# S5 states scanned unit by unit under the projection's weight strips

## The chip, the cores and the metric

One NeuronCore of one Trainium2 chip runs the whole program. The metric is the device time in microseconds; of the runs the median is given. TensorE multiplies matrices, VectorE (DVE), ScalarE (ACT) and GpSimd (POOL) compute elementwise, SyncE (SP) only issues DMAs and waits. Each engine works through its own queue in program order and meets the others at semaphores.

## The reference

Two layers for a prompt of 2048 positions and 8 single-step samples, width 1024. Layer 0 runs a retention branch and an S5 branch side by side, layer 1 is an HGRN2 recurrence. The S5 branch, which the change touches (64 groups of 16 channels, 64 complex states each):

```python
x_re = jnp.einsum('tbgc,gpc->tbgp', ug, bb_re)      # and x_im
# h_t = lb * h_(t-1) + x_t, complex, lb = mag * (cos + i sin)
_, _, h_re, h_im = lax.associative_scan(combine, (a_re, a_im, x_re, x_im), axis=0)
y = jnp.einsum('tbgp,gcp->tbgc', h_re, c_re) - jnp.einsum('tbgp,gcp->tbgc', h_im, c_im)
y = y + d_skip * u
```

## The kernel before

`project_s5` normalises the input, multiplies it by 40 strips of 128 columns of `w_in0`, and runs the S5 recurrence on the side. Everything else (retention, GLU, output projections, layer 1) comes after it, behind a barrier.

**Halves and strips.** The 2048 positions are worked in two halves, `hf` 0 and 1. `prelude(hf)` normalises and transposes the half's tiles into `h_hi` and `h_lo`. Then TensorE does 40 strips: `strip` makes 72 matmuls of 344 columns in half 0 (three blocks) and 48 of 512 in half 1 (two blocks). SyncE loads a strip's weights two strips ahead (L591), GpSimd splits them into `w_hi` and `w_lo` (L678, L680), ScalarE copies the blocks out of PSUM (`evict`, L728 and L732) and stores them to `z`; the first 8 strips are `u`, which SyncE stores to `u_dram` (L612).

**Work between strips.** `STRETCHES` says which strips carry what job; each job's steps follow the strip in TensorE's queue:
- `setup` (half 0, strips 4 to 19): VectorE's `tables` build for two pairs of groups per strip the matrices that carry 8 positions at once; TensorE transposes `w` (L1088) and multiplies `w_apart` and `g` (L1093); they go to `wt_dram`, `kpad`, `g_dram`. After strip 21 `kmats` makes `kmat` out of `kpad` with 8 DMAs (L639). So the recurrence only has to run over 128 chunks of 8 positions a half.
- `into` (8 strips a half): TensorE makes the chunks' inputs of four pairs (L1106), ScalarE copies them into `x`, which holds all 32 pairs.
- `scan(hf)` on VectorE (L986 to L991) runs the complex recurrence over all pairs at once, in segments of 8 chunks. It lies under the strips without a job that follow `into`.
- `out` (8 strips a half, half 0's within half 1): VectorE's `stacks` copies `x` into `h_stack` (L1028), TensorE multiplies `kmat` with `u` (L1116) and `g` with `h_stack` (L1118), ScalarE applies GELU (L777), SyncE stores `y` (L628). SyncE loads `wk`, `gs` and `u` of four pairs for it (L601, L604, L607), or `wk` and `u` for `into` (L597, L607), into two sets of buffers.

VectorE does in order: `prelude(0)`, the powers and factors of the recurrence (L855 to L912), `tables` and `take_k` for 32 pairs, `decode_states`, `scan(0)`, `prelude(1)`, `stacks(0)`, `scan(1)`, `stacks(1)`. TensorE's `prelude(1)` (L1060) comes after strip 39 of half 0.

## Time and profile before

| | us |
|---|---|
| median of 3 runs | 3718.71 |
| lowest and highest | 3714.18, 3720.71 |
| profiled execution | 3713.49 |
| its span, first to last instruction | 3711.7 |
| TensorE busy | 3191.5 (86% of the span) |
| VectorE busy | 1431.3 (39%) |
| ScalarE busy | 1003.4 (27%) |
| GpSimd busy | 936.7 (25%) |
| mean granted clock of TensorE | 0.892 |

The span is that of one profiled execution; `project_s5` takes its first 1283 us. Busy time of TensorE counts matmuls whose ends overlap, so what is to be read is where it stands idle and what released it. A granted clock of 1.00 is 2.4 GHz, 0.50 is 1.2 GHz. L12 is line 12 of the kernel; the names are those of its tiles, with `p_` for this phase.

### The profile page before, as it was taken

Reading aid. Unit: us, or ns where it says so; the run is one execution under the profiler, and the core shown is the slowest. Engines: PE = TensorE matmul, PEld = TensorE weight load, DVE = VectorE, ACT = ScalarE, POOL = GpSimd, SP = SyncE. Lnnn points to the kernel's source line nnn. Section 1 sums busy time; section 2 is a strip of 40 time slices with the busy share of each in tenths; the row PEclk is TensorE's granted clock in tenths of the full one; section 3 lists DMA queues with packets and bytes.
Section 4 is the critical chain, followed back from the end, with each engine's and each line's share of the span. In section 5 each row is a group of like instructions: output and inputs, shape, how many; then the busy total and the mean of one; then the engine's idle time right before and its main releaser. Section 6 shows DMA issues by size and latency. Waiting matters only on the chain. (4 is left out here: it accounts for less than half of the span.)

```text
span 3711.7 us, 46938 instructions
## 1 busy us (share of the span) xinstructions
PE 3191.5 (86%) x16972; PEld 2891.6 (78%) x16972; DVE 1431.3 (39%) x2425; ACT 1003.4 (27%) x1675; POOL 936.7 (25%) x461
## 2 busy tenths in 40 slices
PE   7999985789938787499499978999999949999599
PEld 6999984678737676299488848999999948889487
DVE  6893396111961088443200022000000057776422
ACT  3211112211101143333200023111111168887122
POOL 2222340112501176011111200111111136554021
PEclk8999996999969999699799987999999966666799
DMA  4436332664325365442423222222222122323433
GB/s 129 127 122 206 117 98 61 167 179 137 108 70 157 113 239 162 165 119 85 170 90 110 82 79 88 68 68 68 68 77 76 51 100 89 113 85 99 158 136 109
DMA packets 374896, 421.74 MB, mean 114 GB/s; under 512 B 39937, under 2 KB 325249, under 8 KB 367665
## 3 DMA queue, kind: packets, MB, share of 16 engines
q1 hardware_dynamic: 204368, 315.69, 27.0%
q10 hardware_dynamic: 170464, 105.23, 9.1%
q8 instruction: 37, 0.61, 0.1%
q14 instruction: 27, 0.21, 0.0%
HBM read 273.66 MB, written 151.39 MB: 115 GB/s over the span
## 5 line engine op out<-in xcount | busy, mean ns | idle before, releaser
L1072 PE MATMUL p_psum<-p_h_hi,p_w_hi 128*128 128x344 f32 (+1 forms) x1600 | 566.4, 354 | 0.8 <-ACT p_y L777 0.8
L1072 PE MATMUL p_psum<-p_h_hi,p_w_lo 128*128 128x344 f32 (+1 forms) x1600 | 560.9, 351 | 0.0
L1072 PE MATMUL p_psum<-p_h_lo,p_w_hi 128*128 128x344 f32 (+1 forms) x1600 | 559.5, 350 | 0.0
L400 PE MATMUL p_psum<-p_h_hi,p_w_hi 128*128 128x408 f32 (+1 forms) x1280 | 448.5, 350 | 0.9 <-DVE p_h_lo L326 0.9
L400 PE MATMUL p_psum<-p_h_hi,p_w_lo 128*128 128x408 f32 (+1 forms) x1280 | 448.2, 350 | 0.0
L400 PE MATMUL p_psum<-p_h_lo,p_w_hi 128*128 128x408 f32 (+1 forms) x1280 | 448.0, 350 | 0.0
L1218 PE MATMUL c_psum<-c_wo_hi,c_m_hi 128*128 128x512 f32 (+1 forms) x816 | 319.2, 391 | 76.6 <-POOL c_m_lo L1202 76.6
L678 POOL CAST p_w_hi<-p_w_raw 128x1024 fp32r<-128x1024 f32 x80 | 105.5, 1319 | 936.5 <-PE p_psum L1072 772.8
L1072 PEld LDWEIGHTS p_psum<-p_h_hi,p_w_hi 128*128 128x128 f32 x1600 | 301.6, 189 | 34.0 <-issue 7.1
L1072 PEld LDWEIGHTS p_psum<-p_h_hi,p_w_lo 128*128 128x128 f32 x1600 | 301.6, 189 | 29.0
L1072 PEld LDWEIGHTS p_psum<-p_h_lo,p_w_hi 128*128 128x128 f32 x1600 | 301.7, 189 | 28.1
L1218 PE MATMUL c_psum<-c_wo_lo,c_m_hi 128*128 128x512 f32 (+1 forms) x816 | 318.5, 390 | 0.0
L1218 PE MATMUL c_psum<-c_wo_hi,c_m_lo 128*128 128x512 f32 (+1 forms) x816 | 318.4, 390 | 0.0
L1881 DVE TENSOR_TENSOR hg_top<-hg_bounds 128x8 f32<-128x8 f32 x1 | 0.2, 167 | 733.0 <-DMA hg_head_w<-in_hg_norm_w 733.0
L277 ACT ACTIVATE p_out<-p_psum 128x408 f32<-128x408 f32 (+1 forms) x160 | 82.4, 515 | 640.9 <-PE p_psum L400 640.9
L1202 POOL TENSOR_TENSOR c_m_lo<-c_m_raw,c_m_hi 128x2048 fp32r<-128x2048 f32 (+3 forms) x34 | 112.5, 3310 | 565.4 <-ACT c_m_hi L1262 565.4
L728 ACT ACTIVATE p_out<-p_psum 128x344 f32<-128x344 f32 (+1 forms) x160 | 82.5, 515 | 625.8 <-PE p_psum L1072 625.8
L400 PEld LDWEIGHTS p_psum<-p_h_hi,p_w_hi 128*128 128x128 f32 x1280 | 241.3, 188 | 1.9 <-issue 0.9
L400 PEld LDWEIGHTS p_psum<-p_h_lo,p_w_hi 128*128 128x128 f32 x1280 | 241.3, 189 | 1.0
L400 PEld LDWEIGHTS p_psum<-p_h_hi,p_w_lo 128*128 128x128 f32 x1280 | 241.2, 188 | 0.9
L1218 PEld LDWEIGHTS c_psum<-c_wo_hi,c_m_hi 128*128 128x128 f32 (+1 forms) x816 | 149.1, 183 | 113.6 <-issue 77.0
L1238 DVE TENSOR_TENSOR c_xo<-c_psum,c_xi 128x1024 f32<-128x1024 f32 (+1 forms) x34 | 41.6, 1224 | 492.7 <-PE c_psum L1218 492.7
(276 smaller groups left out, 5599.8 us busy)
## 6 DMA issues: line engine op xcount, KB each, us to landing
p_w_raw<-in_w_in SPq DMA_DIRECT2D x112, 512.0 KB, 4.1
z<-p_out ACTq DMA_DIRECT2D x64, 512.0 KB, 3.2
z<-p_out ACTq DMA_DIRECT2D x32, 1024.0 KB, 5.6
hg_raw<-z SPq DMA_DIRECT2D x16, 2048.0 KB, 9.4
rt_raw<-z SPq DMA_DIRECT2D x16, 1536.0 KB, 7.0
p_u<-u_s SPq DMA_DIRECT2D x32, 584.0 KB, 7.9
c_m_raw<-m SPq DMA_DIRECT2D x16, 1024.0 KB, 6.7
u_s<-p_out SPq DMA_DIRECT2D x128, 73.0 KB, 3.3
```

The lines of the kernel that those rows point to most:

```text
L277: act.activation(out_flat[par][:, c0:c0 + n], psum[:, b, 0:n], ACT.Copy).then_inc(ev_done, 1)
L400: ins = pe.matmul(psum[:, b, 0:n], w[par][:, k, :], h[:, k, c0:c0 + n], start=(k == 0 and j == 0), stop=(k == KD - 1 and j == 2))
L678: pool.tensor_copy(w_hi[par][:], w_raw[par][:]).then_inc(w_hi_done, 1)
L728: act.activation(out_flat[par][:, c0:c0 + n], bank[:, 0:n], ACT.Copy).then_inc(ev_done, 1)
L1072: ins = pe.matmul(bank, wv[par][:, k, :], h[:, k, c0:c0 + n], start=(k == 0 and j == 0), stop=(k == KD - 1 and j == 2))
L1202: pool.tensor_tensor(m_lo[par][:, :, 0:n], m_raw[par][:, :, 0:n], m_hi[par][:, :, 0:n].bitcast(F32), ALU.subtract).then_inc(m_lo_done, 1)
L1218: ins = pe.matmul(psum[0:n, par, half, :], m[par][:, k, 0:n], w[:, k, cols], start=(k == 0 and j == 0), stop=(k == n_k - 1 and j == 2))
L1238: dve.tensor_tensor(xo[par][0:n, :], psum[0:n, par, :, :].rearrange("p h c -> p (h c)"), xi[par][0:n, :], ALU.add).then_inc(sum_done, 1)
L1881: link(dve.tensor_tensor(top[:], bounds[:, 0], bounds[:, 1], ALU.max))
```

## The change

There is no `scan` phase and no `x` for all pairs. The work is cut into 16 units of two pairs a half (`UP = 2`, `NU = 16`), and each unit is done around one strip: TensorE's `into` ahead of the strip, VectorE's `unit` under it, TensorE's `out` behind it, then GELU and stores. The stretches with a unit are strips 22 to 37 in half 0 and 10 to 25 in half 1. `unit` multiplies the inputs by a table of turned-back angles (`turn_re`, `turn_im`), so that the complex recurrence becomes two real ones with the decay `mag8`, scans these with the hardware's scan, multiplies by the table again and writes `h_stack`. The table is built on VectorE ahead of `tables`, by doubling (`further`). The sample states are made at the same place. `s_stack`, the old sample states, is loaded by four more DMAs among the first loads of S5 parameters. Weights `wk`, `km`, `gs` and `u` have two buffers each, picked by `par`; `h_stack` has one. `y_mm` starts at 2 and grows by one with each `out`, `y_done` starts at 1 and grows by one with each unit's GELU. `a_same`, `a_swap`, `a_pow`, `a_im`, `decode_states`, `scan` and `stacks` are gone.

```diff
-STRETCHES = (((0, 2, None), (2, 2, None), (4, 4, "setup"), (8, 12, "setup"), (20, 2, None), (22, 8, "into"),
-              (30, 8, None), (38, 2, None)),
-             ((0, 2, None), (2, 6, "out"), (8, 2, "out"), (10, 8, "into"), (18, 8, None), (26, 8, "out"),
-              (34, 4, None), (38, 2, None)))
+STRETCHES = (((0, 2, None), (2, 2, None), (4, 4, "setup"), (8, 12, "setup"), (20, 2, None), (22, 16, "unit"),
+              (38, 2, None)),
+             ((0, 2, None), (2, 6, None), (8, 2, None), (10, 16, "unit"), (26, 12, None), (38, 2, None)))
...
+            def load_unit(half, n, i, par):
+                sp.dma_start(wk[par], wt_dram[bass.ds(n * UP, UP)].rearrange("j p c n -> p j c n"))\
+                    .then_inc(slot_ld[par], 16)
+                sp.dma_start(km[par], kmat[bass.ds(n * (2 * UP), 2 * UP)].rearrange("g p n -> p g n"))\
+                    .then_inc(slot_ld[par], 16)
+                sp.dma_start(gs[par], g_dram[bass.ds(n * UP, UP)].rearrange("j p q n -> p j q n"))\
+                    .then_inc(slot_ld[par], 16)
+                sp.dma_start(u[par], u_dram[half, i, 2 * UP * par:2 * UP * (par + 1)].rearrange("g r ch c -> (r ch) g c"))\
+                    .then_inc(slot_ld[par], 16)
...
-                        q = i * 2 + (q0 + par)
-                        if job == "into":
-                            sp.wait_ge(x_mm, i * 8 + (32 * half + 4 * (q0 + par) + 4))
-                            sp.dma_start(wk[par][:], wt_dram[bass.ds(i * 8 + 4 * (q0 + par), 4)]
-                                         .rearrange("j p c n -> p j c n")).then_inc(slot_ld[par], 16)
-                        if job == "out":
-                            sp.wait_ge(y_mm, i * 8 + (32 * half + 4 * (q0 + par) + 4))
-                            sp.dma_start(wk[par][:].rearrange("p j q n -> p (j q) n"),
-                                         kmat[bass.ds(i * 16 + 8 * (q0 + par), 8)].rearrange("g p n -> p g n"))\
-                                .then_inc(slot_ld[par], 16)
-                            sp.dma_start(gs[par], g_dram[bass.ds(i * 8 + 4 * (q0 + par), 4)]
-                                         .rearrange("j p q n -> p j q n")).then_inc(slot_ld[par], 16)
-                        if job in ("into", "out"):
-                            sp.dma_start(u[par][:], u_dram[half, q].rearrange("g r ch c -> (r ch) g c"))\
-                                .then_inc(slot_ld[par], 16)
+                        if job == "unit":
+                            sp.wait_ge(y_mm, i * 2 + (NU * hf + par + 2))
+                            load_unit(hf, i * 2 + par, i, par)
...
+                        if job == "unit":
+                            unit_stores(hf, i, par)
...
+            def unit_stores(half, i, par):
+                at = i * 2 + (NU * half + par)
+                sp.wait_ge(y_done, at + 2)
+                for jj in range(UP):
+                    for c in range(2):
+                        row = (2 * UP * par + 2 * jj + c) * GC
+                        sp.dma_start(y_dram[half, bass.ds(i * (4 * UP * GC) + row, GC), :, :]
+                                     .rearrange("o t c -> t o c"), y[par][jj][:, c, :]).then_inc(y_st[par], 16)
...
-                if job == "into":
+                if job == "unit":
                     kmats()
                     for par in range(2):
                         sp.wait_ge(stored[par], stores_before(0, N_U + par))
+                    sp.wait_ge(k_done, NPAIR + 2)
+                    sp.wait_ge(kmat_st, 16 * L8)
                 strips(0, s0, n, job)
...
+                        if job == "unit":
+                            act.wait_ge(y_mm, i * 2 + (NU * hf + par + 3))
+                            act.wait_ge(y_st[par], i * 64 + (64 * (NU // 2) * hf + CREDIT))
+                            for jj in range(UP):
+                                ins = act.activation(y[par][jj], ps[:, 6 + jj, 0:2 * YCH]
+                                                     .rearrange("p (q n) -> p q n", q=2), ACT.Gelu_apprx_tanh)
+                            ins.then_inc(y_done, 1)
...
+            dve.tensor_copy(cos8[:], cos[:])
+            dve.tensor_copy(sin8[:], sin[:])
+            link(dve.tensor_copy(mag8[:], mag[:]))
+            for _ in range(3):
+                dve.tensor_tensor(t0[:], cos8[:], cos8[:], ALU.mult)
+                dve.tensor_tensor(t1[:], sin8[:], sin8[:], ALU.mult)
+                dve.tensor_tensor(turns[:], cos8[:], sin8[:], ALU.mult)
+                link(dve.tensor_tensor(red[:], mag8[:], mag8[:], ALU.mult))
+                dve.tensor_tensor(cos8[:], t0[:], t1[:], ALU.subtract)
+                dve.tensor_scalar(sin8[:], turns[:], 2.0, None, ALU.mult)
+                link(dve.tensor_copy(mag8[:], red[:]))
+            dve.memset(turn_re[:, :, 0], 1.0)
+            dve.memset(turn_im[:, :, 0], 0.0)
+            dve.tensor_copy(turn_re[:, :, 1], cos8[:])
+            link(dve.tensor_copy(turn_im[:, :, 1], sin8[:]))
+            def further(k, jl, jn):
+                shape = [P, jn, k]
+                ta, tb, tc, td = (o[:, 0:jn * k].rearrange("p (j k) -> p j k", k=k) for o in (xt[0], xt[1], xn[0], xn[1]))
+                js, near, far = slice(jl, jl + jn), slice(1, k + 1), slice(k + 1, 2 * k + 1)
+                at_re = turn_re[:, js, k:k + 1].broadcast_to(shape)
+                at_im = turn_im[:, js, k:k + 1].broadcast_to(shape)
+                dve.tensor_tensor(ta, turn_re[:, js, near], at_re, ALU.mult)
+                dve.tensor_tensor(tb, turn_im[:, js, near], at_im, ALU.mult)
+                dve.tensor_tensor(tc, turn_re[:, js, near], at_im, ALU.mult)
+                link(dve.tensor_tensor(td, turn_im[:, js, near], at_re, ALU.mult))
+                dve.tensor_tensor(turn_re[:, js, far], ta, tb, ALU.subtract)
+                link(dve.tensor_tensor(turn_im[:, js, far], tc, td, ALU.add))
+            k = 1
+            while k < CHH:
+                for part in range(max(1, k * NPAIR // D)):
+                    jn = min(NPAIR, D // k)
+                    further(k, part * jn, jn)
+                k *= 2
+            s_tmp = xt[0][:, 0:2 * NPAIR * NS].rearrange("p (c j n) -> p c j n", c=2, n=NS)
+            for c in range(2):
+                dve.tensor_tensor(s_new[:, c], s_old[:, c], bcast(l_same[:, c, :], 2, NS), ALU.mult)
+                ins = dve.tensor_tensor(s_tmp[:, c], s_old[:, 1 - c], bcast(l_swap[:, c, :], 2, NS), ALU.mult)
+            link(ins)
+            for c in range(2):
+                ins = dve.tensor_tensor(s_new[:, c], s_new[:, c], s_tmp[:, c], ALU.add)
+            ins.then_inc(setup_done, 1)
+            dve.wait_ge(setup_done, 2)
...
+            def unit(half, i, par):
+                base, pairs = i * (2 * STEPS) + (NU * half + par) * STEPS + 1, bass.ds(i * (2 * UP) + UP * par, UP)
+                at = i * 2 + (NU * half + par)
+                got = ps[:, 4:4 + UP, 0:2 * IN].rearrange("p j (c n) -> p j c n", c=2)
+                re, im = bcast(turn_re[:, pairs, :], 2, 2), bcast(turn_im[:, pairs, :], 2, 2)
+                done = [0]
+                def step(ins):
+                    done[0] += 1
+                    ins.then_inc(step_done, 1)
+                def settle():
+                    dve.wait_ge(step_done, base + done[0])
+                settle()
+                dve.wait_ge(hs_done, at + 1)
+                dve.wait_ge(x_mm, at + 1)
+                step(dve.tensor_tensor(m_re[:, :, :, 1:XC], got[:, :, :, NS + 1:IN], re[:, :, :, 1:XC], ALU.mult))
+                step(dve.tensor_tensor(m_im[:, :, :, 1:XC], got[:, :, :, NS + 1:IN], im[:, :, :, 1:XC], ALU.mult))
+                if half == 0:
+                    s_out = s_new[:, :, pairs, :].rearrange("p c j n -> p j c n")
+                    step(dve.tensor_tensor(s_out, s_out, got[:, :, :, 0:NS], ALU.add))
                 else:
...
+                    step(dve.tensor_copy(h_in[:, :, :, 0], h_last[:, :, pairs].rearrange("p c j -> p j c")))
+                settle()
+                step(dve.tensor_tensor(h_in[:, :, 0, 1:XC], m_re[:, :, 0, 1:XC], m_im[:, :, 1, 1:XC], ALU.add))
+                step(dve.tensor_tensor(h_in[:, :, 1, 1:XC], m_re[:, :, 1, 1:XC], m_im[:, :, 0, 1:XC], ALU.subtract))
+                settle()
+                for jj in range(UP):
+                    decay = mag8[:, bass.ds(i * (2 * UP) + (UP * par + jj), 1)].broadcast_to([P, XC])
+                    for c in range(2):
+                        step(dve.tensor_tensor_scan(h_turned[:, jj, c, :], decay, h_in[:, jj, c, :], 0.0,
+                                                    ALU.mult, ALU.add))
+                settle()
+                step(dve.tensor_tensor(m_re, h_turned, re, ALU.mult))
+                step(dve.tensor_tensor(m_im, h_turned, im, ALU.mult))
+                settle()
+                dve.wait_ge(y_mm, at + 2)
+                for q in range(2):
+                    rows = slice(q * NP, (q + 1) * NP)
+                    step(dve.tensor_tensor(h_stack[0:NP, :, q, 0:XC], m_re[rows, :, 0, :], m_im[rows, :, 1, :],
+                                           ALU.subtract))
+                    step(dve.tensor_tensor(h_stack[NP:P, :, q, 0:XC], m_re[rows, :, 1, :], m_im[rows, :, 0, :],
+                                           ALU.add))
+                step(dve.tensor_tensor(h_last[:, 0, pairs], m_re[:, :, 0, CHH], m_im[:, :, 1, CHH], ALU.subtract))
+                step(dve.tensor_tensor(h_last[:, 1, pairs], m_re[:, :, 1, CHH], m_im[:, :, 0, CHH], ALU.add))
+                assert done[0] == STEPS, done
+                dve.tensor_copy(h_stack[:, :, :, XC:YCH], s_stack[:, pairs, :, :]).then_inc(hs_done, 1)
+            def units(half):
+                with dve.Fori(0, NU // 2) as i:
                     for par in range(2):
...
+                        unit(half, i, par)
...
+            for e in range(2):
+                dve.wait_ge(wt_st[e], 16 * (NPAIR // 2) + CREDIT)
+                dve.wait_ge(g_st[e], 16 * (NPAIR // 2) + CREDIT)
+            dve.wait_ge(k_done, NPAIR + 2)
+            link(dve.memset(h_in[:, :, :, 0], 0.0))
+            dve.sem_inc(step_done, 1)
+            dve.sem_inc(hs_done, 1)
+            units(0)
             prelude(1)
...
+            units(1)
...
+                    pe.wait_ge(y_done, NU + 1)
...
+            def into(half, i, par):
+                at = i * 2 + (NU * half + par)
+                pe.wait_ge(slot_ld[par], i * 64 + (64 * (NU // 2) * half + 64))
+                pe.wait_ge(hs_done, at + 1)
+                for jj in range(UP):
+                    for q in range(2):
+                        for c in range(2):
+                            ins = pe.matmul(ps[q * NP:(q + 1) * NP, 4 + jj, c * IN:(c + 1) * IN],
+                                            wk[par][:, jj, c, q * NP:(q + 1) * NP],
+                                            u[par][:, 2 * jj + q, 0:IN], start=True, stop=True)
+                ins.then_inc(x_mm, 1)
+            def out(half, i, par):
+                at = i * 2 + (NU * half + par)
+                pe.wait_ge(hs_done, at + 2)
+                pe.wait_ge(y_done, at + 1)
+                for jj in range(UP):
+                    for q in range(2):
+                        bank = ps[:, 6 + jj, q * YCH:(q + 1) * YCH]
+                        pe.matmul(bank, km[par][:, 2 * jj + q, :], u[par][:, 2 * jj + q, UCH - YCH:UCH],
+                                  start=True, stop=False)
+                        ins = pe.matmul(bank, gs[par][:, jj, q, :], h_stack[:, jj, q, :], start=False, stop=True)
+                ins.then_inc(y_mm, 1)
...
+                        if job == "unit":
+                            into(hf, i, par)
                         strip(hf, s0, i, par)
+                        if job == "unit":
+                            out(hf, i, par)
```

## Rows read from the trace of the kernel before

**Rows 1.** The page's first line.
```profile
span 3711.7 us, 46938 instructions
```
**Rows 2.** Who waited for whom, TensorE, 0 to 1300 us: total, times, longest.
```profile
PE p_psum L1116 <- DVE p_h_stack L1028: 60.7, 8, 56.9
PE p_psum L1116 <- DMA p_u<-u_s: 50.0, 15, 6.4
PE p_psum L1060 <- issue: 48.9, 1, 48.9
```
**Rows 3.** Two stretches: length, each engine's busy time (instructions), granted clock, DMA share, GB/s.
```profile
594.89:1015.66 420.77, 380.48 (x1872) 312.21 (x1872) 148.44 (x240) 86.65 (x149) 106.54 (x52) 0.94 0.51 143
...
1072.51:1283.30 210.79, 188.22 (x880) 156.81 (x880) 28.06 (x124) 28.01 (x58) 37.37 (x22) 0.95 0.48 134
```
**Rows 4.** Instructions of TensorE in order of time: start, length, line, operation.
```profile
101.11 0.44 PE L1088 MATMUL p_psum<-p_ident,p_x 128*128 128x128 f32 x2
...
335.24 2.14 PE L1106 MATMUL p_psum<-p_u,p_wk 128*64 128x137 f32 x32
...
430.34 2.14 PE L1106 MATMUL p_psum<-p_u,p_wk 128*64 128x137 f32 x32
...
594.89 1.51 PE L1060 MATMUL p_psum<-p_ident,p_xn 128*128 128x128 f32 x6 [48.89 <-issue]
...
1093.29 0.40 PE L1118 MATMUL p_psum<-p_h_stack,p_xn 128*128 128x137 f32 x2
1093.52 0.28 PE L1116 MATMUL p_psum<-p_u,p_wk 128*128 128x137 f32 x1
```
**Rows 5.** The same of ScalarE: the first root of half 1, a GELU.
```profile
550.11 0.29 ACT L703 ACTIVATE p_stat<-p_stat,p_eps 128x1 f32<-128x1 f32 x1
...
1113.94 0.40 ACT L777 ACTIVATE p_y<-p_psum 128x274 f32<-128x274 f32 x1 [3.52 <-PE p_psum L1118]
```
**Rows 6.** The same of SyncE's DMA issues (start, length of all, count).
```profile
315.74 4.43 SPq L639 DMA_DIRECT2D kmat<-kpad  x2
...
352.74 0.35 SPq L591 DMA_DIRECT2D p_w_raw<-in_w_in  x1
...
353.91 0.37 SPq L607 DMA_DIRECT2D p_u<-u_s  x1
...
1094.85 6.63 SPq L628 DMA_DIRECT2D y<-p_y  x8
1102.05 0.35 SPq L591 DMA_DIRECT2D p_w_raw<-in_w_in  x1
...
1103.90 0.37 SPq L607 DMA_DIRECT2D p_u<-u_s  x1
```
**Rows 7.** DMA issues, us to landing: window 352 to 355, 1102 to 1105, whole span.
```profile
p_u<-u_s SPq DMA_DIRECT2D x1, 584.0 KB, 6.2
...
p_u<-u_s SPq DMA_DIRECT2D x1, 584.0 KB, 8.5
...
kmat<-kpad SPq DMA_DIRECT2D x8, 512.0 KB, 7.6
```
**Rows 8.** TensorE after two pauses: length, busy, granted clock, DMA share, GB/s.
```profile
41.11:46.15 5.04, 5.04 (x18) 0.50 0.01 3
1072.51:1077.20 4.69, 4.69 (x20) 0.50 0.05 12
```
**Rows 9.** Instructions of VectorE in order of time, around the tables' setup.
```profile
52.38 0.69 DVE L894 TENSOR_TENSOR p_x<-p_x 128x512 f32<-128x512 f32 x1
...
65.86 0.76 DVE L918 TENSOR_TENSOR p_x<-p_x 128x256 f32<-128x256 f32 x2
66.65 1.11 DVE L930 TENSOR_TENSOR p_x<-p_x 128x128 f32<-128x128 f32 x1
...
67.89 2.94 DVE L918 TENSOR_TENSOR p_x<-p_x 128x256 f32<-128x256 f32 x2
70.87 0.29 DVE L930 TENSOR_TENSOR p_x<-p_x 128x128 f32<-128x128 f32 x1
...
76.41 0.36 DVE L943 COPY p_w_apart<-p_x 64x32 f32<-64x32 f32 x2
...
101.22 0.26 DVE L959 COPY p_kt<-p_psum 32x112 f32<-32x112 f32 x1 [19.52 <-PE p_psum L1093]
```
**Rows 10.** VectorE by line and form: count, busy us, mean ns, idle before.
```profile
L1908 DVE TENSOR_TENSOR_SCAN hg_cum<-hg_ones,hg_log_f 128x128 f32<-128x128 f32 x96 | 31.6, 405 | 6.2 <-ACT hg_log_f L1817 6.2
...
L987 DVE TENSOR_TENSOR p_h_swap<-p_x,p_a_im 128x960 f32<-128x960 f32 x14 | 27.0, 1926 | 0.0
```

More of the change, by code:

```diff
@@ L405 @@
 SETUP_0 = 4
[L406 to L407 removed]
+UP = 2
+NU = NPAIR // UP
 def rounds(eng, n, body):
@@ L491, in project_s5 @@
         pt = [sb(f"pt{i}", [P, NPAIR, 2]) for i in range(2)]
-        a_same, a_swap = sb("a_same", [P, 2, NPAIR]), sb("a_swap", [P, 2, NPAIR])
+        mag8, cos8, sin8 = (sb(n, [P, NPAIR]) for n in ("mag8", "cos8", "sin8"))
+        turn_re, turn_im = sb("turn_re", [P, NPAIR, XC]), sb("turn_im", [P, NPAIR, XC])
+        s_stack = sb("s_stack", [P, NPAIR, 2, NS])
         l_same, l_swap = sb("l_same", [P, 2, NPAIR]), sb("l_swap", [P, 2, NPAIR])
@@ L545, in stores_before @@
             return CREDIT + sum(store_units(h, k) for h in range(2) for k in range(s % 2, N_P0, 2) if (h, k) < (hf, s))
-        def slots_in(hf, s0, job):
-            before = sum(n for s, n, j in STRETCHES[hf] if j == job and s < s0)
-            return before % NSLOT, (hf if job == "into" else 0 if hf == 1 and s0 < 20 else 1)
-        def loads_before(half, job):
-            return (NSLOT // 2) * 16 * {"into": 0, "out": 2}[job] + half * (NSLOT // 2) * 16 * 5
         block = ctx.enter_context(nc.Block())
@@ L653, in _ @@
             for s0, n, job in STRETCHES[1]:
-                if job == "out" and s0 == 2:
-                    sp.wait_ge(tp_done, 2 * NTH + 1)
-                    sp.wait_ge(x_mm, 32 + 8)
-                if job == "into":
-                    sp.wait_ge(y_mm, 32 + 8)
+                if job == "unit":
                     for par in range(2):
                         sp.wait_ge(stored[par], stores_before(1, N_U + par))
-                if job == "out" and s0 > 20:
-                    sp.wait_ge(x_mm, 64 + 8)
                 strips(1, s0, n, job)
-            sp.wait_ge(scan_done, 3)
+            sp.wait_ge(hs_done, 2 * NU + 1)
             sp.dma_start(out_p, h_last[:]).then_inc(out_st, 16)
             sp.wait_ge(out_st, 32)
-            for pp in range(SLOT):
-                sp.wait_ge(y_st[pp], 32 * 2 * NSLOT + CREDIT)
+            for par in range(2):
+                sp.wait_ge(y_st[par], 64 * NU + CREDIT)
         @block.gpsimd
@@ L1022, in stacks @@
-            def stacks(half):
-                with dve.Fori(0, NPAIR // 2) as i:
-                    for par in range(2):
-                        dve.wait_ge(y_mm, i * 2 + (NPAIR * half + par + 7))
-                        for q in range(2):
-                            for c in range(2):
-                                ins = dve.tensor_copy(h_stack[par][c * NP:(c + 1) * NP, q, :],
-                                                      x[q * NP:(q + 1) * NP, c, bass.ds(i * 2 + par, 1), NS:NS + YCH]
-                                                      .rearrange("p j n -> p (j n)"))
-                        ins.then_inc(hs_done, 1)
@@ L1045, in _ @@
             pe.sem_inc(blk_done, BLKS)
-            pe.sem_inc(x_mm, 8)
-            pe.sem_inc(y_mm, 8)
+            pe.sem_inc(y_mm, 2)
             pe.sem_inc(k_mm, 2)
@@ L1124, in _ @@
             for s0, n, job in STRETCHES[0]:
-                if job == "into":
+                if job == "unit":
                     pe.wait_ge(wt_done, NPAIR + 2)
```

172 lines of the change are left out of this document (25 added, 147 removed).

## The prediction

> **What bounds the kernel now.** First the page: one execution spans 3711.7 us [rows 1]. Then the waits of TensorE up to 1300 us, which is the S5 projection that the change touches [rows 2]: four numbers hold nearly all the idleness a change could give back. TensorE is silent 48.9 us ahead of the prelude of half 1 and 56.9 us ahead of the last stretch of output steps (the longest of the eight waits for `h_stack`); both times VectorE is inside `scan`, the phase over all states. The other seven waits for `h_stack` make 60.7 - 56.9 = 3.8 us, and the output steps wait 15 times for the load of `u`, 50.0 us. Then two windows that hold these output steps [rows 3]: their mean granted clock is 0.94 and 0.95. Half speed for a time t loses t/2 of work, so they lose 0.06 x 420.8 + 0.05 x 210.8 = 35.8 us; 12 us of that is the 24 us prelude, which runs at 0.50 before and after the change, so 24 us belong to the pauses. All the rest of this phase is strips: TensorE is the bound, and what counts is how long it stands still.
>
> **The row that decides** is how strips and steps follow each other on TensorE [rows 4]. From 335.24 to 430.34 lie seven pitches of strip plus `into` step of four pairs: 13.59 us each, and the step takes 2.07, so a strip takes 11.5 us. Half as many pairs give an `into` step of 1.0 us. An output step makes a matmul pair each 0.23 us, 16 for four pairs, so 1.9 us for two. Matmul work is the same before and after. So I sum only pauses.
>
> **Removed.** (a) The scan of half 0: the prelude then waits only for the first normalised tile. ScalarE has its root at 550.4 [rows 5], VectorE needs 1.5 us, TensorE can start at 552 instead of 594.9: -43. (b) The scan of half 1: -56.9. (c) The waits of the output steps: -50.0 and -3.8. (d) Their slow clock: -24. Together -178 us.
>
> **Added: the loads of each unit.** In the changed loop TensorE runs into(n), strip, out(n), into(n+1). The queue of SyncE runs, in one iteration, weight strip, wait, four loads of unit n, then `unit_stores(n)`, which waits until the GELU of unit n is done. So the four loads of unit n+1 stand behind the stores of unit n in program order. The wait itself says the same: `y_mm` starts at 2 and `at + 2` is asked for, which is met only when out(n-1) has run, though two sets of buffers exist. So nothing of unit n+1 is loaded under strip n, and into(n+1) is the next thing TensorE has to do. After out(n): two GELUs of 0.40 us [rows 5] and the handover, 0.9; four stores at a pitch of (6.63 - 0.62)/7 = 0.86 and 0.9 to 1.3 until the weight strip is issued [rows 6], so that comes at 0.9 + 3 x 0.86 + 1.0 = 4.5 us. From its issue until `u` is there: 1.17 + 6.2 = 7.4 us for 1608 KB on an empty queue, 1.85 + 8.5 = 10.4 us for 2120 KB behind stores [rows 6, 7]. Now it is 512 + 3 x 256 + 292 = 1572 KB with five issues behind four stores: I take 8.3, nearer the first row, whose bytes it has. Pause: 4.5 + 8.3 + 0.2 = 13.0 us, bounds 11.9 and 15.1.
>
> **The clock after such a pause.** Strips begin at half speed for 5.0 us after the first prelude, and for 4.7 us after the pause of 56.9 us [rows 8]. Each costs half, 2.4 us. The Trainium skill (TensorE: Matmul & The Clock Gate, What's actually happening) says that for modelling the ramp is under 1% of a typical span; by that one would leave it out and come to 3963. Here it recurs 31 times, 74 us or 2%. The same page (Loop structure matters more than you think) warns of a wait for a DMA inside the loop; this change makes such a loop.
>
> So 13.0 + 2.4 = 15.4 us for 30 units: +462. The first unit of half 1 is loaded ahead, nothing. The first of half 0: the last `kmat` copy is issued by 320.2 at the latest, from 315.74 on, and lands 7.6 us after its issue [rows 6, 7], about 326; the queue waits for it, then weight strip and loads: 326 + 0.7 + 8.3 = 335, while TensorE is ready at 335.2 - 11.5 = 323.7: 11 + 2.4 = +13.
>
> By the page's rates (DMA: Bandwidth & Descriptors, Measured: 341 GB/s for 1 MB; Anatomy of one DMA: some 2 us fixed) 1.61 MB would land in 6.7 us, an estimate; the row has 7.4, so the row is used. By the page the sum would be 48 us less.
>
> **Added: the angle table.** `further` runs 8 times with 6 operations, 6 x 32 x 127 = 24,384 elements. A 128x512 operation takes 0.69 us, 1.35 ns an element [rows 9]: 33 us. Three doublings (21 small ones and three copies, some 0.15 us each), memsets and `s_new`: 7 us; four removed copies -0.9. So 39 us of VectorE ahead of the first `tables`, which began at 65.9. GpSimd's weight pair falls in every 11.4 us and blocks VectorE: 2.94 instead of 0.76 for a pair of multiplies, 1.11 instead of 0.29 for the next, 3.0 us; four times by then, 12 us. `tables` starts at 117, its second `w_apart` is written 7.9 us later (76.8 - 65.9 - 3.0) at 125. TensorE wants it at 101.1 [rows 4]. The cover was VectorE's idle 19.5 us [rows 9]; it is used up. +24, and 2.4 for the clock: +26. Bounds: without blocking +14; at 1.93 us for 960 elements, as the scan's strided operations run [rows 10], +42.
>
> **At nothing:** the chain of a unit on VectorE, two PSUM and two SBUF operations on 512 elements (2.8), six on 256 (2.6), four scans at 0.41 [rows 10], five small ones, 7.8 us with one blocking of 3.0 makes 10.8. It lies under strip plus slow start, 11.5 + 2.4 = 13.9. Its cover is 3 us; were it gone, TensorE would wait at out(n). Behind SyncE's waits stand only these stores, loads and weight strips; a weight strip is asked for a whole period later, so GpSimd stays early. The four `s_stack` loads fit in SyncE's idle time while it waits for the first tile. The tail after strip 39 of half 1 is as before.
>
> **Sum.** -178 + 462 + 13 + 26 = +323 us. The profiled execution took 3713.5 us (span 3711.7), 5 us under the median of the runs, 3718.7. So 4037 for an execution like it, and 4040 against the median.
>
> **Rivals.**
> 1. The loads are hidden: the pause is short and the change wins its 178 us back. The place is the same gap between out(n) and into(n+1). With no pause it would be 3713.5 - 178 + 13 + 26 = 3575. It decides at (178 - 39)/30 = 4.6 us a unit with clock. For it: four buffers are doubled and a strip of 11.5 us would cover 8.3 us. Against: the issue of the weight strip alone comes 4.5 us after out(n). 3%.
> 2. VectorE becomes the bound: with the strided price of 2 ns an element the chain takes 14 + 3 = 17 us, 3.4 over its cover, times 32: 4150. For it: cross-partition writes of `h_stack` and broadcasts are not in the trace in this form. Against: a plain 512 takes 0.69, the scan 0.41. 7%.
> 3. The clock doesn't come back within 5 us, since the loop now pauses 13 of 28 us. Strips at half speed take 11 us more than now, 9 more than I count: +270, 4310. Against: it came back in 5 us after both longer pauses. 3%.
> 4. The pause is hidden half, by loads far faster or an earlier issue, and all ends within 0.2% of before: 2%.
>
> **Chances.** The forecast, slower by some 8 to 10%: 85%. Its own bounds are the pause (-33, +63) and the table (-12, +16). Range 3965 to 4130. It leaves out rivals 1 and 3, most of 2, and the ends of the sum. Faster by over 0.2%: 0.03; within 0.2%, about what a measurement of this kernel tells from no change: 0.02; slower: 0.95.
>
> **What would show it.** Right: TensorE waits for a DMA of `u`, `wk` or `km` at each `into`, 11.9 to 15 us, 30 times, and no wait of 40 us or more remains; each `into` and the start of the strip run at clock 0.50 for about 5 us; the first table step waits over 20 us for `w_apart`; output steps never wait for `h_stack`. Wrong: a pause under 5 us at `into`; waits at output steps for VectorE; strips at 0.50 throughout; or a SyncE queue in which loads of unit n+1 are issued under strip n.

## The result, and the profile after

The changed kernel takes 4043.11 us (median; 4042.55 to 4048.38), 3718.89 before on the same chip: ratio 1.0877, 95% interval 1.0858 to 1.0896. The forecast was 4040, slower by 8 to 10%. The profiled execution spans 4040.9 us. Of the 329.2 us between the two spans, 328.1 lie in `project_s5`, which ends at 1611.4 us instead of 1283.3; what follows takes as long as before.

First the waits of TensorE in that phase of the changed kernel, in the columns of [rows 2]:

```profile
PE p_psum L1090 <- DMA p_shared<-u_s: 408.6, 32, 14.6
PE p_psum L1066 <- DVE p_xn L790: 37.7, 14, 16.3
PE p_psum L1123 <- DVE p_w_apart L959: 19.7, 4, 15.7
PE p_psum L1066 <- issue: 6.0, 1, 6.0
```

The two large waits for VectorE of [rows 2] are gone: 48.9 ahead of the prelude has become 6.0, and no output step waits for `h_stack`. In their place stands one wait at each `into` step. Summed, TensorE's waits were 194.4 us in the phase (the three of [rows 2], 33.5 inside the preludes and 1.3 of small ones) and are now 472.0: +277.6. Its busy time rose from 1088.6 to 1139.2 with the same 6152 matmuls: +50.6, the slow clock. Together 328.2, so nothing is left over. The phase as one window of each kernel, before and then after (columns as in [rows 3]):

```profile
0.00:1283.30 1283.30, 1088.60 (x6152) 970.54 (x6152) 651.03 (x1237) 232.16 (x460) 321.22 (x164) 0.92 0.44 127
```

```profile
0.00:1611.40 1611.40, 1139.20 (x6152) 1011.04 (x6152) 530.12 (x1363) 240.89 (x421) 280.19 (x164) 0.84 0.34 95
```

VectorE has less to do than before (530 us instead of 651), and the kernel is slower. Now one unit after. TensorE in order of time, the unit that starts at 598.99 and the next one's `into` (compare [rows 4]):

```profile
598.99 2.15 PE L1090 MATMUL p_psum<-p_shared 128*64 128x137 f32 x16 [12.97 <-DMA p_shared<-u_s]
601.07 0.66 PE L1078 MATMUL p_psum<-p_h_hi,p_w_hi 128*128 128x344 f32 x1
601.52 0.49 PE L1078 MATMUL p_psum<-p_h_lo,p_w_hi 128*128 128x344 f32 x1
...
604.37 0.32 PE L1078 MATMUL p_psum<-p_h_hi,p_w_lo 128*128 128x344 f32 x1
...
629.74 1.63 PE L1090 MATMUL p_psum<-p_shared 128*64 128x137 f32 x11 [13.74 <-DMA p_shared<-u_s]
```

A period is 30.75 us here, 13.74 of it a pause. The step and the strip's first matmuls run at half speed (0.49 us, later 0.32, where the busy times of neighbours overlap); the window of the first 5 us confirms it, as in [rows 8]. These two units are among the slower ones: behind the 15 pauses of half 0 a strip takes between 11.9 and 13.2 us, against 11.4 without a pause.

```profile
599.00:604.00 5.00, 5.00 (x26) 4.64 (x27) 2.45 (x6) 0.00 (x0) 0.00 (x0) 0.50 0.00 0
629.74:634.50 4.76, 4.76 (x25) 4.40 (x26) 2.16 (x6) 0.00 (x0) 0.00 (x0) 0.50 0.00 0
```

And the pause between the two: ScalarE's work behind the output step, then SyncE's queue (compare [rows 5, 6]):

```profile
616.10 1.28 ACT L760 ACT_TABLE_LOAD   x1 [1.48 <-PE p_psum L1105]
617.40 0.69 ACT L760 ACTIVATE p_shared<-p_psum 128x274 f32<-128x274 f32 x2
```

```profile
618.26 3.12 SPq L629 DMA_DIRECT2D y<-p_shared  x4
621.58 0.35 SPq L598 DMA_DIRECT2D p_w_raw<-in_w_in  x1
622.20 0.38 SPq L582 DMA_DIRECT2D p_shared<-wt_s  x1
622.78 0.37 SPq L584 DMA_DIRECT2D p_shared<-kmat  x1
623.24 0.46 SPq L586 DMA_DIRECT2D p_shared<-g_s  x1
623.89 0.37 SPq L588 DMA_DIRECT2D p_shared<-u_s  x1
```

TensorE ends at 629.74 - 13.74 = 616.00. Then: table load, GELU and handover 2.26, four stores and the handover 3.32, weight strip and loads 2.31, landing of `u` 5.85. Each of the four waits for the one ahead.

### The profile page after: what moved, and what is told of

It is laid out like the page before. It is cut to its first block and busy times, and to the rows that moved or that the text cites. A ratio compares the mean times of both kernels' runs of the same rounds, so it can differ in the third digit from the quotient of the medians.

```text
span 4040.9 us, 47040 instructions
## 1 busy us (share of the span) xinstructions
PE 3240.1 (80%) x16972; PEld 2930.2 (73%) x16972; DVE 1310.0 (32%) x2551; ACT 1010.9 (25%) x1636; POOL 895.7 (22%) x461
## 5 line engine op out<-in xcount | busy, mean ns | idle before, releaser
L1078 PE MATMUL p_psum<-p_h_hi,p_w_hi 128*128 128x344 f32 (+1 forms) x1600 | 585.7, 366 | 0.0
L1078 PE MATMUL p_psum<-p_h_lo,p_w_hi 128*128 128x344 f32 (+1 forms) x1600 | 574.5, 359 | 0.0
L1078 PE MATMUL p_psum<-p_h_hi,p_w_lo 128*128 128x344 f32 (+1 forms) x1600 | 573.5, 358 | 0.0
L1090 PE MATMUL p_psum<-p_shared 128*64 128x137 f32 x512 | 67.7, 440 | 408.6 <-DMA p_shared<-u_s 408.6
L673 POOL CAST p_w_hi<-p_w_raw 128x1024 fp32r<-128x1024 f32 x80 | 86.8, 1085 | 1305.8 <-PE p_psum L1078 1157.8
L1090 PEld LDWEIGHTS p_psum<-p_shared 128*64 128x64 f32 x512 | 54.2, 217 | 415.4 <-DMA p_shared<-u_s 225.2
L1078 PEld LDWEIGHTS p_psum<-p_h_hi,p_w_hi 128*128 128x128 f32 x1600 | 314.5, 197 | 43.5 <-issue 14.7
L1078 PEld LDWEIGHTS p_psum<-p_h_lo,p_w_hi 128*128 128x128 f32 x1600 | 314.5, 197 | 29.6
L1078 PEld LDWEIGHTS p_psum<-p_h_hi,p_w_lo 128*128 128x128 f32 x1600 | 312.8, 196 | 30.8
L1002 DVE TENSOR_TENSOR p_shared<-p_psum,p_turn_re 128x512 f32<-128x512 f32 x32 | 22.1, 692 | 815.2 <-PE p_psum L1090 815.2
L399 PEld LDWEIGHTS p_psum<-p_h_hi,p_w_hi 128*128 128x128 f32 x1280 | 241.3, 188 | 1.9 <-issue 0.9
L399 PEld LDWEIGHTS p_psum<-p_h_hi,p_w_lo 128*128 128x128 f32 x1280 | 241.3, 189 | 1.0
L399 PEld LDWEIGHTS p_psum<-p_h_lo,p_w_hi 128*128 128x128 f32 x1280 | 241.3, 188 | 1.0
```

The source lines that it names most:

```text
L399: ins = pe.matmul(psum[:, b, 0:n], w[par][:, k, :], h[:, k, c0:c0 + n], start=(k == 0 and j == 0), stop=(k == KD - 1 and j == 2))
L673: pool.tensor_copy(w_hi[par][:], w_raw[par][:]).then_inc(w_hi_done, 1)
L1002: step(dve.tensor_tensor(m_re[:, :, :, 1:XC], got[:, :, :, NS + 1:IN], re[:, :, :, 1:XC], ALU.mult))
L1078: ins = pe.matmul(bank, wv[par][:, k, :], h[:, k, c0:c0 + n], start=(k == 0 and j == 0), stop=(k == KD - 1 and j == 2))
L1090: ins = pe.matmul(ps[q * NP:(q + 1) * NP, 4 + jj, c * IN:(c + 1) * IN], wk[par][:, jj, c, q * NP:(q + 1) * NP], u[par][:, 2 * jj + q, 0:IN ...
```

## The experiments

Two theories stood for the pause. **A:** the loads of unit n+1 stand behind the stores of unit n in SyncE's order, and the stores wait for the GELU. **B:** the wait `y_mm >= at + 2` holds them. The prediction named both; the first four runs below take them apart. All ratios are against runs of the kernel before on the same chip: 3725.72 us for the wait, the stores, both edits and the 70 extra matmuls; 3723.39 for the order alone, the scans, the `s_stack` loads and the table; 3723.65 for the 80 extra matmuls and the last run.

**Only the wait, one step back.**

```diff
-                            sp.wait_ge(y_mm, i * 2 + (NU * hf + par + 2))
+                            sp.wait_ge(y_mm, i * 2 + (NU * hf + par + 1))
```

> Changed kernel with one number less: SyncE's wait ahead of load_unit asks y_mm for at + 1 instead of at + 2, so the wait itself would let unit n+1 be loaded under strip n. Theory (the loads stand behind unit_stores(n) in SyncE's program order, so this wait is met long before): nothing moves, 4043 us within 0.2%, and TensorE waits for DMA at the into steps 409 us as now, 13.3 a unit. Rival 1 (the y_mm wait is what holds the loads): the pauses vanish, 3590 us. Rival 2 (the transfers themselves are too slow for a unit): also 4043, so this run does not tell it from the theory; the next two do.

4051.78 us, 1.088 (1.0861 to 1.090). TensorE's waits for `u` are 412.5 us in 31. That B alone holds the loads is out.

**Only the stores to ScalarE's queue**, behind its GELU; the wait as it was.

```diff
-                        if job == "unit":
-                            unit_stores(hf, i, par)
...
                             ins.then_inc(y_done, 1)
+                            act.wait_ge(y_done, i * 2 + (NU * hf + par + 2))
+                            for jj in range(UP):
+                                for c in range(2):
+                                    row = (2 * UP * par + 2 * jj + c) * GC
+                                    act.dma_start(y_dram[hf, bass.ds(i * (4 * UP * GC) + row, GC), :, :]
+                                                  .rearrange("o t c -> t o c"), y[par][jj][:, c, :])\
+                                        .then_inc(y_st[par], 16)
```

> Changed kernel with the four stores of y issued by ScalarE after its GELUs instead of by SyncE; the wait on y_mm is left at at + 2. SyncE can now issue the loads of unit n+1 as soon as out(n) has signalled, and the weight strip is issued earlier. Theory: the pause falls from 13.3 to the issue and landing of 1.06 MB, some 6.5 us (6 to 7.5), 30 times, clock cost unchanged: 3840 us (3820 to 3870). Rival 1 (order is not the cause, transfers are): the bytes and their bandwidth are the same, little over 1 us a unit is saved, 4000 or more. Rival 2 (stores on ScalarE's queue delay its evictions): 3840 plus a new wait of TensorE for ScalarE.

3867.71 us, 1.0382 (1.0365 to 1.0399), above the centre but in the range. The pauses fall from 13.3 to 7.3 us ((229.1 - 10.8)/30):

```profile
PE p_psum L1095 <- DMA p_shared<-u_s: 229.1, 31, 10.8
```

The time of GELU and stores leaves the path; the issue and landing of the loads stay, since the wait still asks for the output step.

**Both edits.**

> Both edits together: stores issued by ScalarE, and y_mm asked for at + 1. Theory: the loads of unit n+1 are issued when out(n-1) is done and land under strip n; all but the first pause vanish (409 - 10 = 399 us) and with them 30 slow starts of some 1.9 us (into 2.1 instead of 1.1 us, strip 12.0 to 12.9 instead of 11.6): 4043 - 399 - 57 = 3587 us, range 3570 to 3620, faster than both kernels. Rival (VectorE's chain of a unit, 7.4 us measured without GpSimd beside it, 10.4 with, becomes late under a strip of 11.4): waits for h_stack at the output steps, 1 to 3 us a unit, 3620 to 3680. Rival (transfers can't keep up): pauses of several us remain at into, over 3650.

3583.07 us, 0.9619 (0.9603 to 0.9635): faster than before. The pause is gone:

```profile
PE p_psum L1095 <- DMA p_shared<-u_s: 11.9, 2, 10.8
```

Two `into` steps of this run, fourteen units apart:

```profile
380.01 1.20 PE L1095 MATMUL p_psum<-p_shared 128*64 128x137 f32 x16
...
583.29 0.97 PE L1095 MATMUL p_psum<-p_shared 128*64 128x137 f32 x12
```

The pitch is (583.29 - 380.01)/14 = 14.52 us, where the changed kernel, with its steps from 360.86 to 808.16, has 447.30/15 = 29.82. The difference of 15.30 is a pause of 13.2 (the mean of half 0) and 2.1 of slow clock. So A and B both hold, one behind the other: either alone keeps a pause.

**The same by order alone.** Stores stay with SyncE, and the line of the wait stays as it is; but behind it unit n+1 is loaded instead of unit n, ahead of `unit_stores(n)`, and the first unit ahead of the loop. So the loads of a unit now ask for the output step two units back, as in the first experiment, and this one edit takes away both A and B.

```diff
-                def two(i):
+                def two(i, last=False):
...
-                        if job == "unit":
+                        if job == "unit" and not (last and par):
                             sp.wait_ge(y_mm, i * 2 + (NU * hf + par + 2))
-                            load_unit(hf, i * 2 + par, i, par)
+                            load_unit(hf, i * 2 + (par + 1), i + par, 1 - par)
...
-                rounds(sp, n // 2, two)
+                if job == "unit":
+                    load_unit(hf, 0, 0, 0)
+                    rounds(sp, n // 2 - 1, two)
+                    two(n // 2 - 1, True)
+                else:
+                    rounds(sp, n // 2, two)
```

> The changed kernel with the order of SyncE's queue alone changed: in the iteration of unit n it loads unit n+1, after the wait for out(n-1), and then waits for the GELU of unit n and stores it; the first unit of a half is loaded ahead of the loop. Stores stay on SyncE. Theory (what costs is that the loads stand behind a wait for out(n), not who issues the stores or how many bytes move): the pauses at into vanish but for the first, as in run e4_both: 3587 us (3575 to 3620). Rival (ScalarE's issuing of the stores, a second queue, was what helped in e4_both): pauses of 3 us or more remain and it stays above 3650.

3580.37 us, 0.9619 (0.9603 to 0.9635), the same as with both edits; the longest wait for `u` is the first one, 9.3 us. It is the order of the queue, not the engine that stores, nor the number of DMAs.

**The slow clock by itself.** Behind each output step of half 0, 70 extra matmuls of 344 columns into an unused bank fill most of the pause; nothing reads them.

```diff
                            out(hf, i, par)
+                            if hf == 0:
+                                for k in range(70):
+                                    pe.matmul(ps[:, 3, 0:344], h_hi[:, k % KD, 0:P], h_hi[:, k % KD, 0:344],
+                                              start=True, stop=True)
```

> Changed kernel with 70 extra matmuls of 344 columns after each output step of half 0, written to a PSUM bank that half 0 does not use and nobody reads: some 11 us of work inside a pause of 12.1 to 14.5 us, so the loads still end the pause. Theory (each pause costs a slow start of 1.9 us besides itself): the granted clock stays at 1.00 over the units of half 0, 15 x 1.9 = 28 us less, 4015 us (4005 to 4025). Rival 1 (slow starts come from something other than the pause): 4043. Rival 2 (the extra matmuls slow the transfers or outlast them): over 4043, with no wait for DMA left at the into steps of half 0.

4040.85 us, 1.0844 (1.0826 to 1.0862), some 12 us less than the changed kernel by the two ratios, whose intervals overlap, where 28 were expected. The trace is clearer: the pitch of the `into` steps of half 0 falls from 29.82 to 28.73 us, 16 us over 15 units. Two things were missed. The extra matmuls behind the last unit cover no pause: 11.3 us on top. And in 6 of the 15 units behind extra matmuls half speed came after all, at pauses of 2.2 to 3.5 us (other pauses, up to 2.9 us, passed without it), as here inside the strip, past an `into` step at full clock:

```profile
409.59 11.28 PE L1119 MATMUL p_psum<-p_h_hi 128*128 128x344 f32 x70
...
423.05 1.20 PE L1090 MATMUL p_psum<-p_shared 128*64 128x137 f32 x16 [2.18 <-DMA p_shared<-u_s]
424.18 0.66 PE L1078 MATMUL p_psum<-p_h_hi,p_w_hi 128*128 128x344 f32 x1
424.64 0.49 PE L1078 MATMUL p_psum<-p_h_lo,p_w_hi 128*128 128x344 f32 x1
```

So the same with 80:

> The changed kernel, with 80 extra matmuls of 344 columns into an unused bank behind each out step of half 0 (12.9 us, the run with 70 took 11.3 and left pauses of 1.3 to 3.5 us). Theory that the slow start comes from the pause alone and that the 1.3 to 3.5 us left were enough to bring it back inside the strip in many units: strips of half 0 now take 11.6 us in nearly all units, and the time is 15 x 1.9 = 28 us under the changed kernel, 4015 (4010 to 4022) if that has 4043. Rival, that the half speed inside strips has another cause than the pause in front of them: strips of 13.1 us stay as often as with 70, and the time is within 5 us of that run, 4032 to 4041.

4029.78 us, 1.0827 (1.0809 to 1.0845), above the expected range of 4010 to 4022. The mean pause left is 0.9 us, and none of the 15 strips behind extra matmuls has half speed any more. Mean granted clock from 400 to 850 us: 0.78 in the changed kernel, 0.97 with 70, 0.99 with 80.

```profile
400.00:850.00 450.00, 429.67 (x2886) 422.33 (x2884) 105.79 (x271) 60.52 (x111) 58.30 (x34) 0.99 0.31 87
```

Its `into` steps run from 363.08 to 786.38, a pitch of 28.22, 1.6 under the 29.82 of the changed kernel although extra matmuls and rest make 0.5 more than the pause did (12.86 + 0.87 - 13.2): the clock was worth 2.1 us a unit, as the pitches above say. The expected 4015 left out the 12.9 us behind the last unit again; with them it is 4028. The time lies between the theory and the rival's 4032 to 4041 and does not decide; but the rival, another cause than the pause, wanted as many slow strips as with 70, and there is none: out.

**Was VectorE's chain well covered?** On top of both edits each unit scans five times, 16 scans more, each waited for.

```diff
                    for c in range(2):
-                        step(dve.tensor_tensor_scan(h_turned[:, jj, c, :], decay, h_in[:, jj, c, :], 0.0,
-                                                    ALU.mult, ALU.add))
+                        for again in range(5):
+                            step(dve.tensor_tensor_scan(h_turned[:, jj, c, :], decay, h_in[:, jj, c, :], 0.0,
+                                                        ALU.mult, ALU.add))
+                            settle()
```

> The kernel of run e4_both with each of the four scans of a unit done five times, each waited for: 16 scans more, some 7.4 us more on VectorE, so that its chain takes 14.8 instead of 7.4 us. Theory (VectorE's chain lies under the strip of 11.4 us with a cover of about 4 us, and becomes the bound beyond it): TensorE waits 3.4 us for h_stack at each output step, 32 x 3.4 = 109, and perhaps a slow start of up to 2 us each: 3690 us, up to 3750. Rival 1 (VectorE is hidden by far more, since TensorE is the bound throughout): 3583. Rival 2 (the chain is already at the edge): the whole 7.4 us shows, 3820.

3884.46 us, 1.0434 (1.0416 to 1.0451), some 190 above the central expectation and above both rivals. TensorE's wait for `h_stack`, and VectorE in order of time, from the first operation of a unit:

```profile
PE p_psum L1110 <- DVE p_shared L1039: 219.6, 32, 7.9
```

```profile
413.03 0.69 DVE L1007 TENSOR_TENSOR p_shared<-p_psum,p_turn_re 128x512 f32<-128x512 f32 x1 [5.92 <-PE p_psum L1097]
...
415.35 9.31 DVE L1022 TENSOR_TENSOR_SCAN p_shared<-p_mag,p_shared 128x129 f32<-128x129 f32 x20
424.86 1.19 DVE L1026 TENSOR_TENSOR p_shared<-p_shared,p_turn_re 128x516 f32<-128x516 f32 x1 [0.21 <-DVE p_shared L1022]
425.98 2.83 DVE L1027 TENSOR_TENSOR p_shared<-p_shared,p_turn_im 128x516 f32<-128x516 f32 x1
```

The scans add 9.31 - 1.38 = 7.9 us, and a longer chain now meets GpSimd's pair on the weights, which runs from 424.46 to 428.25 there: 1.19 + 2.83 instead of 1.39, 2.6 more. The chain takes 18.0 us under a strip of 11.6; TensorE waits 219.6 us for `h_stack`, 6.8 a unit, and each wait brings a slow start of 2.6 (pitch 23.96, less 14.52 and 6.8): the matmul pairs of the output step follow each other every 0.46 us instead of 0.23. Without the extra scans the chain takes 7.4 and waits nowhere.

**The setup, on top of both edits.** First the four `s_stack` loads behind the x tiles, with a semaphore of their own (`stack_ld`):

```diff
-            for c in range(2):
-                for q in range(2):
-                    sp.dma_start(s_stack[c * NP:(c + 1) * NP, :, q, :], a["s5_s0"][q * NP:(q + 1) * NP, c, :, :])\
-                        .then_inc(s5_ld, 16)
             for t in tiles_of(0)[2:]:
                 load_x(0, *t)
...
+            for c in range(2):
+                for q in range(2):
+                    sp.dma_start(s_stack[c * NP:(c + 1) * NP, :, q, :], a["s5_s0"][q * NP:(q + 1) * NP, c, :, :])\
+                        .then_inc(stack_ld, 16)
```

> The kernel of run e4_both (3583 us there), with the four loads of s_stack issued after the last tile of half 0 and on a semaphore of their own, instead of among the first S5 parameters. In the changed kernel their issue holds SyncE's queue from 7.9 to 18.6 us (one takes 6.8 us) and the third tile is asked for at 18.6 instead of 15.3, the first strip starts at 45.6 instead of 41.1. Theory (this is the 4.5 us by which the whole kernel starts late): the first strip at 41 to 42, 3579 us, a gain of 4.5 us, which is at the edge of what the timing tells; the profile decides it. Rival (the late start comes from the tile loads themselves, not from the queue): first strip at 45 or later, 3583.

3579.27 us, 0.9615 (0.9598 to 0.9631): by the interval the time can't be told from that of both edits alone. The trace can: the first strip starts at 40.80 instead of 45.94, and VectorE reaches `diag` at 63.79 instead of 68.95. Then, instead, the doublings of the angle table behind the last `take_k`:

```diff
-            def further(k, jl, jn):
...
             take_k(NPAIR - 1, NPAIR // 2 - 1, 1)
+            def further(k, jl, jn):
...
```

> The kernel of run e4_both with the doubling of the angle table (further) moved behind tables and take_k, right ahead of the first unit. Theory (its 39 us, with GpSimd's blocking, are what makes TensorE wait 20 us for w_apart at strip 4): that wait is gone with its slow start, 21 us; behind strip 19 the table costs some 36 us of VectorE, which fit under strips 20, 21 and the first unit's wait for its loads, some 38 us after VectorE is free: 3562 us (3555 to 3570). Rival 1 (the table does not fit there): TensorE waits for h_stack at the first output step, 5 to 15 us, 3567 to 3577. Rival 2 (the wait at strip 4 has another cause, the s_new operations or the late prelude): little change, 3580.

3568.82 us, 0.9586 (0.9566 to 0.9607), inside the expected range and inside rival 1's. The waits for `w_apart` fall from 20.7 to 1.9 us. Rival 1's wait for `h_stack` at the output step does not come, but the first `into` now waits 18.4 us for VectorE's semaphore, which stood behind the doublings, instead of 10.8 for its loads: 7.6 of the gain come back there. So both moves together, and that semaphore, with what it waits for, ahead of the doublings (these lines stood ahead of `units(0)`):

```diff
            take_k(NPAIR - 1, NPAIR // 2 - 1, 1)
+            for e in range(2):
+                dve.wait_ge(wt_st[e], 16 * (NPAIR // 2) + CREDIT)
+                dve.wait_ge(g_st[e], 16 * (NPAIR // 2) + CREDIT)
+            dve.wait_ge(stack_ld, 64)
+            dve.wait_ge(k_done, NPAIR + 2)
+            link(dve.memset(h_in[:, :, :, 0], 0.0))
+            dve.sem_inc(step_done, 1)
+            dve.sem_inc(hs_done, 1)
+            def further(k, jl, jn):
...
```

> All four parts together: stores issued by ScalarE with the wait one step back (measured 3583.1 on its own), the s_stack loads behind the x tiles (measured -4 to -5 us), the doublings of the angle table behind the last take_k (measured -14 us), and now the semaphore that frees the first into step and the memset of h_in ahead of those doublings, not behind them. Theory: the first unit's into step then waits only for its loads, 10.8 us in place of 18.4, and VectorE's first unit starts when the table is done (349), 10 us before the first out step asks for it, so it may hold that one by some 3 us: 3569 - 4.5 - 5 = 3560 (3554 to 3566). Rival: the first unit's chain on VectorE is late by as much as the into step was, and nothing is gained over the two parts: 3564.

3564.91 us, 0.9568 (0.9552 to 0.9584): the lowest of all runs here, 4.3% under the kernel before, though by the interval not told from the table alone (0.9566 to 0.9607). Between 3560 and the rival's 3564 the time can't decide; the waits show 9.7 for the first load and 6.3 at the first output step, 16.0 together instead of 18.4, so most of the late start came back at the output step, as the rival had it:

```profile
PE p_psum L1099 <- DMA p_shared<-u_s: 10.3, 2, 9.7
PE p_psum L1112 <- DVE p_shared L1048: 6.3, 1, 6.3
```

## Why the prediction was right, step by step

The prediction's terms against the profile after, us:

| term | predicted | measured |
|---|---|---|
| prelude of half 1 no longer behind `scan` | -43 | -42.9 (48.9 to 6.0) |
| last output stretch no longer behind `scan` | -56.9 | -56.9 |
| other waits of output steps | -53.8 | -53.8 |
| pauses at `into`, 30 units | 13.0 each, +390 | 13.28 each, +398.4 |
| first unit of half 0 | +11 | +9.9 |
| first unit of half 1 | 0 | +0.2 |
| waits for `w_apart`, behind the angle table | +24 | +19.7 |
| first strip later, by the `s_stack` loads | 0 | +4.2 (starts 4.5 later) |
| small waits | 0 | -1.3 |
| clock: slow starts less the old ones | +53 | +50.6 |
| sum for the phase | +323 (terms rounded) | +328.1 |

**The pause** held in total and in its parts: weight strip 4.5 us after the output step (4.6 in the units without ScalarE's table load, 5.6 in those with it), and 8.3 from its issue to the landing of `u` (8.2 in the mean). The pauses alternate by about 1.4 us (12.5 and 13.8 in the mean of half 0) because ScalarE loads its activation table ahead of the GELU in every other unit, 1.28 us on the path, 16 times. The prediction had 0.9 for GELU and handover, and that is what the units without a load show; [rows 5] show a GELU without a load, and it did not look for one in the new order. The prediction missed this term; at 1.28 us in every other unit it is small enough to leave the total right. The estimate by the rate and the fixed time of the Trainium skill (DMA: Bandwidth & Descriptors, Measured and Anatomy of one DMA) would have made the pause 1.6 us shorter than assumed; the measured one is 0.3 longer. Both figures stand there for single DMAs that GpSimd issues, and here SyncE issues five in a row, so this is no test of the page.

**The slow clock** was predicted at 2.4 us a unit and is 2.1 to 2.3 in the mean: the pitch less the pause, against 14.52 and 14.35 in the run without pauses. For 31 units that is some 68 us of the 4043; the 80 extra matmuls gave half 0's share of it back. The rule of the Trainium skill (TensorE: Matmul & The Clock Gate, What's actually happening), that the ramp is under 1% of a typical span, does not hold for this loop: it is 1.7% of the span. Rival 3, a clock that stays low, did not come: every strip of half 0 ends at full speed.

**The angle table** has two errors that cancel, so that it is by luck that `tables` starts only 1 us after the forecast. The step "the four `s_stack` loads fit in SyncE's idle time" was wrong. SyncE's queue at the start:

```profile
7.87 10.69 SPq L572 DMA_DIRECT2D p_s_stack<-in_s_s  x4
18.60 1.52 SPq L562 DMA_DIRECT2D p_xt<-in_x_prompt  x1
```

Their issue holds SyncE for 10.69 us, the third x tile is asked for at 18.60, and the first strip starts at 45.59 instead of 41.11. The run that moved them, on top of both edits, has it at 40.80 instead of 45.94, so it was this. VectorE reached the table 4.7 us late as well (`diag` at 68.78, 64.95 before, less 0.9 for copies now gone), and with the loads moved it was 5.2 us earlier. Against that the table, from 69.69 to 118.00 with its blockings, was 3.6 us cheaper than forecast: 1024-element operations follow each other every 1.13 us, 1.1 ns an element where the 512 of [rows 9] made 1.35. VectorE, table and blocking:

```profile
93.44 1.22 DVE L913 TENSOR_TENSOR p_turn_re<-p_xt 128x1024 f32<-128x1024 f32 x1
94.58 2.06 DVE L914 TENSOR_TENSOR p_turn_im<-p_xn 128x1024 f32<-128x1024 f32 x1
96.67 3.31 DVE L909 TENSOR_TENSOR p_xt<-p_turn_re 128x1024 f32<-128x1024 f32 x1
99.91 1.21 DVE L910 TENSOR_TENSOR p_xt<-p_turn_im 128x1024 f32<-128x1024 f32 x1
```

2.06 + 3.31 instead of 2 x 1.22 is one blocking, 2.9 us, while GpSimd's pair runs from 93.97 to 98.90; it comes four times, as assumed. `tables` starts at 118.0, predicted 117, and TensorE waits in two pieces. The sign that the prediction gave, over 20 us at the first table step, did not come: TensorE was 4.5 us late itself, and the first piece is 15.7.

```profile
120.82 0.69 PE L1123 MATMUL p_psum<-p_ident,p_shared 128*128 128x128 f32 x2 [15.69 <-DVE p_w_apart L959]
125.94 0.69 PE L1123 MATMUL p_psum<-p_ident,p_shared 128*128 128x128 f32 x2 [3.44 <-DVE p_w_apart L959]
```

**The chain under the strip.** Rival 2 did not come true. The chain takes 7.4 us, not 10.8: its operations are as priced, and the one blocking of 3.0 does not come. GpSimd's pair starts when the strip is done, falls into the pause, and VectorE is idle then. In the run with both edits there is no pause, and still the pair (421.94 to 425.42) is all but over when the next chain starts at 425.02. VectorE from the first operation to the last of the unit above:

```profile
601.38 0.69 DVE L1002 TENSOR_TENSOR p_shared<-p_psum,p_turn_re 128x512 f32<-128x512 f32 x1 [21.95 <-PE p_psum L1090]
...
603.70 1.38 DVE L1016 TENSOR_TENSOR_SCAN p_shared<-p_mag,p_shared 128x129 f32<-128x129 f32 x4
...
608.60 0.18 DVE L1032 COPY p_shared<-p_s_stack 128x32 f32 x1
```

The broadcasts of the table cost no more than plain operations (0.70 us for 516 elements), and the cross-partition writes little more: 0.42 us each as for 256 plain elements, but 0.45 us apart instead of 0.34. The run with added scans gives one point on where this rival would begin: a chain of 18.0 us makes a wait of 6.8, so a wait would begin at a chain of some 11.2 us, an estimate from that point alone.

**Rival 1**, hidden loads at 3575, is what the kernel does once the loads stand ahead of the stores: 3580 and 3583. So the change as an idea was good for 4%; as built, one order of two blocks in a queue costs 460 us.

## What to carry to other kernels

When a loop is cut into units with double buffers, write down for each queue the order of its waits and issues across one iteration, and ask under which compute the next unit's load is issued. A wait on this unit's result, or on its stores, ahead of the next unit's loads makes the second buffer useless; here that was 13 us of pause and 2 us of clock, 30 times, and it took two edits (or one reordering) to remove, since two separate waits stood in series. Loosening the one that ends first moved nothing, and removing the other alone took 6 of the 13 us, so test them together as well as alone.

## What the runs showed of the hardware that was not expected

- The four `s_stack` loads land in 32-byte pieces (8192 packets of 32 bytes in the trace up to 22 us), and their issue holds SyncE for 10.69 us, against 0.35 to 0.5 us for each load of a unit; moved behind the x tiles it took 6.97 us. What stands behind them in the queue waits: the third x tile is asked for at 18.60 instead of 15.27.
- With short pauses the granted clock can fall late, and not each time: after a pause of 2.2 us the `into` step ran at full clock for 1.2 us and the strip behind it at half speed for some 3.4 us, while a pause of 2.9 us passed without it. With pauses up to 1.9 us it did not happen in the 15 units with 80 extra matmuls.
- ScalarE loads a table 32 times over the units, 1.28 us each, one in two GELUs and one in two rounds of copies; half of them, those at the GELU, stand on TensorE's path only because the pause has ScalarE's GELU in its chain. In the run with both edits they are hidden: its units follow each other at an even 14.5 us.
- What a blocking by GpSimd costs VectorE depends on where it falls: nothing in a pause, 2.9 us in the table, 2.6 us in a chain that is longer than the strip.
